# A chunked delta rule on one core: order of its preparation, size of its inverted blocks, memory map, and the order of terms behind the norms

## The chip, the cores and the metric

The kernel runs on one core of one Trainium2 chip. The metric is the time of one execution on the device in microseconds. Five engines work from queues of their own: TensorE (PE, matrix products into PSUM), VectorE (DVE), ScalarE (ACT), GpSimd (POOL) and SyncE (SP, which starts transfers). They meet at semaphores.

## The reference, cut to what is touched

The first block has a neighbourhood attention and, beside it, a gated delta rule in both directions over 512 tokens (256 of a context, 256 of the sequence); two layers of a second block follow. The delta rule is evaluated in chunks:

```python
def _gdn_chunked(q, k, v, g, beta, s0):
...
    lower = jnp.where(strict, jnp.einsum('bnhid,bnhjd->bnhij', kb, k) * decay, 0.0)
    a_mat = lower + jnp.eye(C, dtype=f32)
    rhs = jnp.concatenate([v * beta[..., None], kb * jnp.exp(gc)[..., None]], axis=-1)
    sol = lax.linalg.triangular_solve(a_mat, rhs, left_side=True, lower=True, unit_diagonal=True)
...
    def step(S, xs):
        qk_i, qd_i, kd_i, u_i, w_i, gt_i = xs
        v_new = u_i - jnp.einsum('bhck,bhkv->bhcv', w_i, S)
        o_i = jnp.einsum('bhck,bhkv->bhcv', qd_i, S) + jnp.einsum('bhij,bhjv->bhiv', qk_i, v_new)
        S = S * gt_i[..., None, None] + jnp.einsum('bhck,bhcv->bhkv', kd_i, v_new)
        return S, o_i
```

In the second block, three layer norms of each layer matter here: `y = (xf - mu) * lax.rsqrt(var + LN_EPS) * g + b` over 1024 features of 256 tokens.

## The kernel before, in words

**Projections.** Every large product is made of three: features and weights are each split in a high and a low part, and PE multiplies high by high, high by low and low by high. Weights come by DMA into a ring of four slots; ACT rounds a slot's high part out (`head`, L1552, two halves a slot, into one of ten early buffers that the table `first_buffer` names), DVE subtracts it (`part`, L2035, again two halves). A projection of 512 columns over 1024 features for two token tiles uses two slots and is 48 matmuls. The last eight ones in the first block are keys and values of the attention (`nak`, `nav`), two gates (`naz`, `dnz`) and four blocks of `g1` (`gate_blocks`). ACT empties a block of `g1` from PSUM with a sigmoid (`gate_block`, L1663), which needs a table other than the exponential of the decays (L1672).

**PSUM.** Its eight banks are given out in strict turn (`open_bank`): the n-th group of products waits until the group eight before it has been emptied (`bankN_empty`); readers wait for `bankN_full`.

**The delta rule.** Here a chunk has 128 tokens, four chunks per direction; both directions d and eight heads run side by side. For a chunk n: POOL makes a masked gate (`gm`, 128x1024) and scaled keys (`kb`, 128x512) for each d (`scaled`); PE sums the gates to decays (`decays`, 32 matmuls), transposes the keys (`scaled_keys`) and multiplies keys by keys (`key_products`, KK); ACT takes the exponential (`Et`) and empties the keys; DVE multiplies KK by it (`lower`, into `Lt`). ACT copies the diagonal blocks together (`compact`, 8 copies), DVE shuffles them into coefficients (`coefficients`), inverts 16x16 blocks in a chain of 30 small products (`invert`, each waiting for the one before) and spreads the result to 32x32 blocks (`X32`, `spread`). From there the inverse grows: first level (`first_level_in` on PE, ACT, `first_level_out`, DVE's `first_level`), second level to 64x64 (`X64`, `Xt`), last level to 128x128 (`last_level_in`, `last_level_out`). `values` multiplies the inverse by what is left of the values behind the state (`remainders`, `Rr`); `state_update`, `state_keys`, `state_queries` carry the state on; `chunk_outputs` closes a chunk.

**Order.** All four engines' orders are written out by hand. PE does `naz`, `dnz`, `g1_0`, then chunk 0's preparation and `g1_1`, chunk 1's around `g1_2`, chunk 0's levels among `g1_3`; then a loop over n does first level, values of n - 1, levels and state by turns. DVE's loop is state step, `lower(n + 1)`, `first_level(n)`, `coefficients`, `invert`, `spread`. POOL waits ahead of its steps for counters of DVE's progress (`na_ready`, `lo_sem(23)`, `X32`, `Lc`).

**Norms.** `layer_norm` on DVE ends with one step over 128x1024 (L2521) per token tile; then PE transposes the tile (`tile_features`), ACT and DVE make its high and low parts, and `features_gemm` multiplies them, with the terms in the order of its last twelve lines.

## Time and profile before

| what | us |
| --- | --- |
| median of 3 runs (lowest, highest) | 1704.97 (1704.33, 1705.43) |
| the profiled execution | 1702.96 |
| its span in the trace | 1701.2 |
| PE busy | 1651.2 |
| DVE busy | 1067.3 |
| ACT busy | 843.4 |
| POOL busy | 51.8 |

Places are given in us from the start of the span. The last product of `nav` ends near 171, `g1_0` begins at 196.1, `g1_3` ends near 261.5, the delta rule's last product near 361.3; behind it come attention, merging and, from about 420, the second block. A row of a timeline is a run of like instructions; in brackets stands how long the engine was idle ahead of it and what it waited for. Weight-bound stretches look different from the delta rule: matmuls of 128x512 follow each other every 0.23 us there, while the delta rule consists of hundreds of small ones between short waits.

### The profile page before, as it was taken

To read this page: it belongs to the slowest core of one execution; us is meant where nothing else is said; L and a number is where in the kernel's file an instruction comes from. 1 tells how busy PE (TensorE), PEld (TensorE's weight loads), DVE (VectorE), ACT (ScalarE), POOL (GpSimd) and SP (SyncE) were. 2 spreads that over 40 slices of the span, in tenths; PEclk is the share of its full clock that TensorE was granted. 3 is DMA by queue.
4 is the path that set the end of the run, shared out by engine and by line. 5 is a ranking of instruction groups with operands and counts; after the bars stand their busy time and mean duration, and the time that the engine had idled before them with its cause. 6 is when DMAs were issued, how large, how long until landed. Compare 5 with 4: busy or idle time off the path is not lost.

```text
span 1701.2 us, 24310 instructions
## 1 busy us (share of the span) xinstructions
PE 1651.2 (97%) x9920; PEld 1353.9 (80%) x9920; DVE 1067.3 (63%) x1599; ACT 843.4 (50%) x1241; POOL 51.8 (3%) x52
## 2 busy tenths in 40 slices
PE   6999998889999999999999999999999999999998
PEld 3878878876788887888878888788878888788886
DVE  3789677764655557546875545655565557865554
ACT  4444577553354435647454444544444546554442
POOL 0000133100000000000000000000000000000000
PEclk9999999999999999999999999999999999999999
DMA  9332421012565555534455555655555434555553
GB/s 364 149 148 100 173 76 28 28 51 99 205 252 183 189 191 198 191 114 174 155 209 183 193 177 198 243 176 195 176 195 199 172 126 160 184 198 185 186 186 111
DMA packets 41518, 285.79 MB, mean 168 GB/s; under 512 B 4416, under 2 KB 6592, under 8 KB 8000
## 3 DMA queue, kind: packets, MB, share of 16 engines
q1 hardware_dynamic: 39664, 270.71, 44.9%
q0 software_dynamic: 1744, 13.53, 2.0%
q8 instruction: 79, 1.29, 0.3%
q14 instruction: 31, 0.25, 0.0%
HBM read 283.17 MB, written 1.05 MB: 167 GB/s over the span
## 4 chain that ended last, share of the span: by engine, by line
PE 89%; DVE 5%; DMA 2%; ACT 2%; issue 2%; SPq 0%; POOL 0%; DVEq 0%; ACTq 0%; POOLq 0%
PE psum L433 86%; PE psum L436 3%; DMA ring<-stream 1%; DVE ring_lo L2035 1%; DVE arena L2029 1%; DMA arena<-stream 1%; DVE cst L2035 0%; DVE cst L2029 0%; DVE cst L2273 0%; ACT w_hi L1552 0%; DVE arena L2518 0%; DVE arena L2521 0%; ACT cst L1552 0%; ACT arena L1552 0%; DVE small L2418 0%
## 5 line engine op out<-in xcount | busy, mean ns | idle before, releaser
L2035 DVE TENSOR_TENSOR ring_lo<-ring,w_hi 128x1024 fp32r<-128x1024 f32 x416 | 489.1, 1222 | 233.1 <-ACT w_hi L1552 232.6
L1552 ACT ACTIVATE w_hi<-ring 128x1024 fp32r<-128x1024 f32 x416 | 415.6, 1053 | 289.7 <-DMA ring<-stream 233.5
L433 PE MATMUL psum<-w_hi,xT_hi 128*128 128x512 f32 (+1 forms) x1184 | 452.5, 391 | 3.8 <-ACT w_hi L1552 1.9
L433 PE MATMUL psum<-ring_lo,xT_hi 128*128 128x512 f32 (+1 forms) x1184 | 449.2, 387 | 2.5 <-DVE ring_lo L2035 2.5
L433 PE MATMUL psum<-w_hi,xT_lo 128*128 128x512 f32 (+1 forms) x1184 | 447.8, 387 | 0.0
L433 PEld LDWEIGHTS psum<-w_hi,xT_hi 128*128 128x128 f32 x1184 | 222.0, 188 | 49.7 <-issue 5.5
L433 PEld LDWEIGHTS psum<-ring_lo,xT_hi 128*128 128x128 f32 x1184 | 222.2, 188 | 48.3 <-DVE ring_lo L2035 5.1
L433 PEld LDWEIGHTS psum<-w_hi,xT_lo 128*128 128x128 f32 x1184 | 222.0, 188 | 45.4
L2029 DVE TENSOR_TENSOR arena<-psum,arena 128x256 f32<-128x256 f32 (+1 forms) x144 | 73.3, 519 | 147.6 <-ACT arena L1860 123.1
L1552 ACT ACTIVATE arena<-psum 128x512 f32<-128x512 f32 (+5 forms) x161 | 84.8, 555 | 144.7 <-PE psum L433 115.7
L433 PE MATMUL psum<-arena 32*32 32x32 f32 (+7 forms) x2088 | 126.6, 240 | 13.3 <-ACT cst L1552 3.8
L433 PE MATMUL psum<-w_hi,hfT_hi 128*128 128x512 f32 x352 | 137.8, 392 | 0.0
L433 PE MATMUL psum<-w_hi,hfT_lo 128*128 128x512 f32 x352 | 137.2, 390 | 0.0
L433 PE MATMUL psum<-ring_lo,hfT_hi 128*128 128x512 f32 x352 | 137.1, 389 | 0.0
L433 PEld LDWEIGHTS psum<-arena 32*32 32x32 f32 (+3 forms) x2088 | 113.3, 144 | 27.0 <-issue 17.1
L1860 ACT ACTIVATE arena<-psum 128x256 f32<-128x256 f32 x88 | 33.5, 383 | 168.2 <-PE psum L433 168.2
L436 PE MATMUL psum<-cst,arena 128*128 128x128 f32 (+1 forms) x676 | 94.7, 275 | 3.9 <-ACT arena L1825 1.7
L436 PEld LDWEIGHTS psum<-cst,arena 128*128 128x128 f32 (+1 forms) x676 | 79.2, 141 | 21.1 <-issue 3.2
L2035 DVE TENSOR_TENSOR ring_lo<-ring,w_hi_first 128x1024 fp32r<-128x1024 f32 x58 | 70.1, 1257 | 20.5 <-ACT w_hi_first L1552 20.2
L433 PEld LDWEIGHTS psum<-w_hi,hfT_lo 128*128 128x128 f32 x352 | 66.1, 188 | 13.8
L433 PEld LDWEIGHTS psum<-ring_lo,hfT_hi 128*128 128x128 f32 x352 | 66.1, 188 | 13.5
L433 PEld LDWEIGHTS psum<-w_hi,hfT_hi 128*128 128x128 f32 x352 | 66.1, 188 | 13.5
(251 smaller groups left out, 1801.8 us busy)
## 6 DMA issues: line engine op xcount, KB each, us to landing
ring<-stream SPq DMA_DIRECT2D x249, 1024.0 KB, 4.8
arena<-ln_params POOLq DMA_DIRECT2D x6, 1024.0 KB, 7.0
arena<-par POOLq DMA_DIRECT2D x2, 1858.0 KB, 10.5
arena<-stream SPq DMA_DIRECT2D x3, 1024.0 KB, 6.9
ring<-rpb_bands SPq DMA_DIRECT2D x4, 512.0 KB, 6.0
cst<-const POOLq DMA_DIRECT2D x1, 1728.0 KB, 7.7
arena<-x_in SPq DMA_DIRECT2D x1, 1024.0 KB, 5.2
arena<-ctx_in SPq DMA_DIRECT2D x1, 1024.0 KB, 8.9
```

Of the source, the lines that this page charges most:

```text
L433: owe(nc.tensor.matmul(o, lhsT, rhs, start=first, stop=last), sem)
L436: owe(nc.tensor.transpose(o, i, ident), sem)
L1552: return A(o, i, ACT.Copy)
L1860: A(hs[:, cb % 2, t, :], ps[:, 0:256], ACT.Silu).then_inc(S(f"silu{L}{f}"), 1)
L2029: return V_.tensor_tensor(o, a, b, ALU.mult)
L2035: return V_.tensor_tensor(o, a, b, ALU.subtract)
```

## The change

It changes four things.

1. The memory map: `sq`, `Xt`, `Lt`, `Et` and the early weight buffers move; the cleared 128x64 blocks `X64` go, and one half of `Et` for chunk 2 takes the free ring slot, so that the slot's next load waits for the outputs of chunk 2.
2. The preparation of chunks 0 to 2 is spread over six projections, `naz` to `g1_3`, instead of four.
3. Only 64x64 blocks are inverted. The last level is gone; the new values come in halves: the early 64 rows (`VE`), their coupling into the late ones (`VC`), which DVE subtracts (`late_remainders`), and the late rows (`VL`).
4. At three norms the last step is cut in two halves that PE can follow one by one, and in `features_gemm` the products of the second low part with tile 0 move behind the high products of tile 1.

All four hand-written orders are new, and POOL's waits are others. Cut to its core:

```diff
+        sq = carve(15360, 4, 1024)
 
...
-        Et = [[carve(at, 8, P) for at in pair] for pair in ((Z + 10240, Z + 11264), (Z + 14848, Z + 2048))]
...
+             [[carve(Z + 14848, 8, P), ring[:, free_slot:free_slot + 1024].rearrange("p (a b) -> p a b", b=P)],
+              [carve(Z + 4096 + 1024 * d, 8, P) for d in range(2)]]
...
-                high_low(0, second)
                 low_high(0, second)
                 high_high(1)
+                high_low(0, second, True)
...
-                    rest = Rr[d] if n else scaled_v(0, d)
-                    o, sem = open_bank(("VN", n, d))
-                    for h in range(8):
-                        mm(o[:, h * 64:(h + 1) * 64], Xt[d][:, h, :], rest[:, h * 64:(h + 1) * 64],
+                    moved(pe, ("Z5", n, d))
+                pe.wait_ge(S("Xt_early"), 2 * n + 2)
+                outs = [open_bank(("VE", n, d)) for d in range(2)]
+                for h in range(8):
+                    for d, (o, sem) in enumerate(outs):
+                        a = early[d]
+                        rest = Rr[d] if n else scaled_v(0, d)
+                        mm(o[a, h * 64:(h + 1) * 64], Xt[d][a, h, a], rest[a, h * 64:(h + 1) * 64],
+                           sem=sem if h == 7 else None)
...
+            def values_coupling(n):
+
+                pe.wait_ge(S("Xt_low"), 2 * n + 2)
+                for d in range(2):
...
+            def values_late(n):
+
+                pe.wait_ge(S("Xt_late"), 2 * n + 2)
+                for d in range(2):
+                    moved(pe, ("VC", n, d))
...
-            gate_blocks(0)(0, KD)
-            for t in range(4):
-                moved(pe, ("dkT", t))
             for d in range(2):
                 for half in range(2):
                     decays(0, d, half)
             scaled_keys(0)
-            steps = gate_blocks(1)
+            steps = in_steps("naz")
             steps(0, 4)
+            for t in range(4):
+                moved(pe, ("dkT", t))
             key_products(0)
             steps(4, KD)
-            steps = gate_blocks(2)
-            steps(0, 4)
+            in_steps("dnz")(0, KD)
             for d in range(2):
                 for half in range(2):
                     decays(1, d, half)
             scaled_keys(1)
+            steps = in_steps("g1_0")
+            steps(0, 4)
+            key_products(1)
             steps(4, KD)
-            key_products(1)
-            first_level_in(0)
-            steps = gate_blocks(3)
-            steps(0, 2)
-            first_level_out(0)
...
+            scaled_keys(2)
+            first_level_in(0)
+            steps = in_steps("g1_1")
+            steps(0, 3)
+            first_level_out(0)
+            steps(3, 6)
+            second_level_in(0)
+            steps(6, KD)
+            steps = in_steps("g1_2")
+            steps(0, 2)
+            second_level_out(0)
+            steps(2, 5)
             decays(2, 1, 0)
             decays(2, 1, 1)
...
+            steps(5, KD)
+            steps = in_steps("g1_3")
+            steps(0, 2)
+            key_products(2)
+            steps(2, KD)
+
+            first_level_in(1)
+            values_early(0)
+            queries()
+            first_level_out(1)
+            values_coupling(0)
+            decays(3, 0, 0)
+            decays(3, 0, 1)
+            second_level_in(1)
+            values_late(0)
+            decays(3, 1, 0)
+            decays(3, 1, 1)
+            scaled_keys(3)
+            second_level_out(1)
+            state_update(0)
+            key_products(3)
+            state_keys(1)
+
+            attention_keys((0, 1))
+            first_level_in(2)
+            values_early(1)
+            attention_keys((2, 3))
+            first_level_out(2)
+            values_coupling(1)
+            second_level_in(2)
+            values_late(1)
+            second_level_out(2)
+            state_update(1)
+            state_keys(2)
+            state_queries(2)
+
+            values_early(2)
+            values_coupling(2)
+            values_late(2)
+            query_products(2, 0)
+            first_level_in(3)
+            state_update(2)
+            query_products(2, 1)
+            first_level_out(3)
+            state_keys(3)
+            second_level_in(3)
+            state_queries(3)
+            second_level_out(3)
+            chunk_outputs(2)
+            query_products(3, 0)
+            values_early(3)
+            query_products(3, 1)
+            values_coupling(3)
+            attention_queries()
+            values_late(3)
             chunk_outputs(3)
...
                 if s == LT_SLOT:
-                    for d in range(2):
-                        summed(sp, ("Y6", 3, d))
+                    summed(sp, ("PO", 2, 1))
...
-            pool.wait_ge(S("na_ready"), 1)
-            summed(pool, ("dnz", 1))
+            summed(pool, ("nak", 3))
...
             scaled(0)
-            scaled(1)
             scaled_values(0)
             pool.wait_ge(S("vb"), 2)
             scaled_values(1)
-            lo, count = lo_sem(23)
-            pool.wait_ge(lo, count + 2)
+            scaled(1)
+            moved(pool, "gc")
             scaled(2)
-            moved(pool, "gc")
-            summed(pool, ("g1_3", 1))
+            for d in range(2):
+                for half in range(2):
+                    moved(pool, ("KK", 1, d, half))
             for d in range(2):
                 nc.gpsimd.memset(Xt[d], 0.0).then_inc(S("zeros"), 1)
-            pool.wait_ge(S("X32"), 4)
+            scaled(3)
+            summed(pool, ("g1_3", 1))
             decayed_keys(0)
-            scaled(3)
             whole_decays(1)
-            pool.wait_ge(S("Lc"), 24)
             for d in range(2):
-                summed(pool, ("VN", 0, d))
+                moved(pool, ("VC", 0, d))
             scaled_values(3)
             pool.wait_ge(S("vb"), 6)
             scaled_values(2)
-            pool.wait_ge(S("X32"), 6)
             decayed_keys(1)
-            pool.wait_ge(S("X32"), 8)
             decayed_keys(2)
             whole_decays(2)
-            for d in range(2):
-                summed(pool, ("Y6", 2, d))
+            pool.wait_ge(S("Xt_low"), 6)
...
+            chunk_decays(0, 0)
+            chunk_decays(0, 1)
+            scaled_keys(0)
+            act.wait_ge(S("hn"), 2)
+            A(nan2, nan_, ACT.Sqrt, bias=eps6, scale=1.0 / 64).then_inc(S("hn2"), 1)
+            head(17)
+            compacts(0)
+            gated_silu("naz", naz)
+            head(19)
+            gated_silu("dnz", dnz)
+            chunk_decays(1, 0)
+            chunk_decays(1, 1)
+            scaled_keys(1)
             head(20)
+            compacts(1)
+            gate_block(0)
             head(21)
-            gate_block(0)
...
-            part(21)
+            part(16)
             moved(dve, "gc")
             note(mul(bcum, beta, egc[:, :, 0:16]))
+            dve.wait_ge(S("hn2"), 2)
+            link(V_.reciprocal(nan2, nan2))
+            link(V_.tensor_scalar(nan2[:, 0:2, :], nan2[:, 0:2, :], DN_SCALE, None, ALU.mult))
+            attention_norms((0,), False)
+            part(17)
             lower(0)
-            part(22)
+            attention_norms((1, 2, 3), False)
             coefficients(0)
+            part(18)
+            invert(0, lambda: part(19))
+            spread(0)
+            attention_norms((4, 5), True)
+            part(20)
+            lower(1)
+            part(21)
+            coefficients(1)
...
+            spread(1)
+            part(24)
+            lower(2)
+            part(25)
+            coefficients(2)
+
+            def within_third():
+                first_level(1)
+                late_remainders(0)
+            invert(2, within_third)
+            spread(2)
+            lower(3)
+            state_values(1)
+            remainders(1)
+            first_level(2)
+            late_remainders(1)
...
                 link(V_.reciprocal(rst[:, t, 0:1], rst[:, t, 0:1]))
-                V_.scalar_tensor_tensor(xs, xs, rst[:, t, 0:1], lnp[:, 1, :], ALU.mult, ALU.add).then_inc(S(nxt), 1)
-                dve.wait_ge(S(nxt), t + 1)
+                for cb in range(2):
+                    half = slice(cb * 512, (cb + 1) * 512)
+                    V_.scalar_tensor_tensor(xs[:, half], xs[:, half], rst[:, t, 0:1], lnp[:, 1, half], ALU.mult, ALU.add)\
+                        .then_inc(S(nxt), 1)
+                dve.wait_ge(S(nxt), 2 * t + 2)
```

Where the instructions now stand, at the three places that the prediction speaks of. POOL, from the scaled values of the context (the row `x3` and the two behind it) to the clearing of `Xt` (MEMSET), before; the two rows of 128x1024 are the gates of chunk 2:

```order
L1441 TENSOR_TENSOR arena<-arena,small 128x512 x3
L1441 TENSOR_TENSOR arena<-arena,small 128x512 [waits vb]
L1441 TENSOR_TENSOR arena<-arena,small 128x512
L1441 TENSOR_TENSOR arena<-small,cst 128x1024 [waits bank7_full,bank2_full,bank6_full,w_lo_done]
L1441 TENSOR_TENSOR arena<-arena,small 128x512
L1441 TENSOR_TENSOR arena<-small,cst 128x1024 [waits bank3_full,bank1_full,bank0_full]
L1441 TENSOR_TENSOR arena<-arena,small 128x512
L1499 MEMSET arena 128x1024 [waits bank3_full,bank5_empty]
L1499 MEMSET arena 128x1024
```

And after, from the gates of chunk 1 on; the third and fourth rows of 128x1024 are those of chunk 2:

```order
L1448 TENSOR_TENSOR arena<-small,cst 128x1024 [waits bank6_full,bank3_full,bank2_full]
L1448 TENSOR_TENSOR arena<-arena,small 128x512
L1448 TENSOR_TENSOR arena<-small,cst 128x1024 [waits bank7_full,bank5_full,bank4_full]
L1448 TENSOR_TENSOR arena<-arena,small 128x512
L1448 TENSOR_TENSOR arena<-small,cst 128x1024 [waits bank1_full,bank4_full,bank0_full,bank1_empty]
L1448 TENSOR_TENSOR arena<-arena,small 128x512
L1448 TENSOR_TENSOR arena<-small,cst 128x1024 [waits bank5_full,bank3_full,bank2_full]
L1448 TENSOR_TENSOR arena<-arena,small 128x512
L1505 MEMSET arena 128x1024 [waits bank2_empty,bank3_empty,bank1_empty,bank0_empty]
L1505 MEMSET arena 128x1024
```

The gates of chunk 2 lose the wait for a low part (`w_lo_done`) and wait only for banks that PE fills.

ACT, from a high part to the sigmoids of a `g1` block, before (`cst<-arena` are the copies of chunk 0's compaction):

```order
L1552 ACTIVATE w_hi_first_55<-ring 128x1024 [waits slots_used,slot1_loaded]
L1552 ACTIVATE w_hi_first_55<-ring 128x1024
L1552 ACTIVATE cst<-arena 32x256 [waits bank1_empty,bank0_empty]
L1552 ACTIVATE cst<-arena 32x256 x3
L1552 ACTIVATE cst<-arena 32x256 [waits bank3_empty,bank2_empty]
L1552 ACTIVATE cst<-arena 32x256 x3
L1552 ACTIVATE w_hi_first_57<-ring 128x1024 [waits bank7_full,slot2_loaded]
L1552 ACTIVATE w_hi_first_57<-ring 128x1024
L1663 ACT_TABLE_LOAD
L1663 ACTIVATE arena<-psum 128x512 [waits bank6_full]
L1663 ACTIVATE arena<-psum 128x512 [waits bank7_full]
```

And after (the copies are those of chunk 1's compaction, the sigmoids those of `g1_0`):

```order
L1554 ACTIVATE w_hi_first_57<-ring 128x1024 [waits slots_used,slot3_loaded]
L1554 ACTIVATE w_hi_first_57<-ring 128x1024
L1554 ACTIVATE cst<-arena 32x256 [waits bank1_empty,bank0_empty]
L1554 ACTIVATE cst<-arena 32x256 x3
L1554 ACTIVATE cst<-arena 32x256 [waits bank3_empty,bank2_empty]
L1554 ACTIVATE cst<-arena 32x256 x3
L1668 ACT_TABLE_LOAD
L1668 ACTIVATE arena<-psum 128x512 [waits bank6_full]
L1668 ACTIVATE arena<-psum 128x512 [waits bank7_full]
L1554 ACTIVATE w_hi_first_55<-ring 128x1024 [waits bank7_full,slot0_loaded]
L1554 ACTIVATE w_hi_first_55<-ring 128x1024
```

In both a compaction stands ahead of the sigmoids; it is chunk 1's now, with the next high part behind the sigmoids and not ahead of them.

PE, keys of chunk 1 (L436) among the projections before, the last decays ahead of them and `g1_2` behind:

```order
L433 MATMUL psum<-cst,arena 128x128 [waits bank1_empty,gm]
L433 MATMUL psum<-cst,arena 128x128 x3
L436 MATMUL psum<-cst,arena 128x128 [waits bank2_empty,kb]
L436 MATMUL psum<-cst,arena 128x128 x3
L436 MATMUL psum<-cst,arena 128x128 [waits bank3_empty,kb]
L436 MATMUL psum<-cst,arena 128x128 x3
L433 MATMUL psum<-w_hi_first_57,hT_hi 128x512 [waits w_lo_done]
L433 MATMUL psum<-ring_lo,hT_hi 128x512
```

And after, keys of chunk 2 (L435), with the decays ahead of them and chunk 0's first level behind:

```order
L432 MATMUL psum<-masking 128x512 [waits outside,bank4_empty,gm]
L432 MATMUL psum<-cst,arena 128x128 x4
L432 MATMUL psum<-masking 128x512 [waits outside,bank5_empty,gm]
L432 MATMUL psum<-cst,arena 128x128 x4
L435 MATMUL psum<-cst,arena 128x128 [waits bank6_empty,kb]
L435 MATMUL psum<-cst,arena 128x128 x3
L435 MATMUL psum<-cst,arena 128x128 [waits bank7_empty,kb]
L435 MATMUL psum<-cst,arena 128x128 x3
L432 MATMUL psum<-arena 32x32 [waits bank1_empty,bank0_empty,X32]
```

The keys of chunk 2 have moved from behind the last level of chunk 0 to a place between `g1_0` and `g1_1`, where their banks 6 and 7 are those that `g1_0` filled.

## Rows read from the trace of the kernel before

**Rows 1.** The page, part 1: PE's busy time, share of the span, instructions.

```profile
PE 1651.2 (97%) x9920; PEld 1353.9 (80%) x9920; DVE 1067.3 (63%) x1599; ACT 843.4 (50%) x1241; POOL 51.8 (3%) x52
```

**Rows 2.** Windows: stretch, length, busy us of each engine, granted clock, DMA share, GB/s.

```profile
299.60:325.10 25.50, 23.27 (x628) 21.67 (x628) 21.68 (x70) 18.85 (x44) 2.30 (x3) 0.93 0.01 3
325.10:361.30 36.20, 33.85 (x747) 32.64 (x746) 18.58 (x29) 15.77 (x36) 5.40 (x5) 1.00 0.25 89
```

**Rows 3.** Timeline of PE: start us, us, engine, line, operation, tiles, shapes, count [idle <-releaser].

```profile
193.14 1.91 PE L436 MATMUL psum<-cst,arena 128*128 128x128 f32 x16
194.88 1.42 PE L433 MATMUL psum<-small,cst 128*128 128x32 f32 x12
...
207.15 3.73 PE L433 MATMUL psum<-cst,arena 128*128 128x128 f32 x32
210.72 1.04 PE L436 MATMUL psum<-cst,arena 128*128 128x128 f32 x8
...
241.40 2.06 PE L433 MATMUL psum<-arena 64*128 64x128 f32 x32 [0.78 <-ACT arena L1663]
...
243.76 1.29 PE L433 MATMUL psum<-arena 32*32 32x32 f32 x128 [0.30 <-DVE arena L2306]
```

**Rows 4.** Timeline of PE: a last-level step, what follows it, `values(2)` and the row behind.

```profile
319.84 0.24 PE L433 MATMUL psum<-arena 64*64 64x64 f32 x1 [0.77 <-ACT cst L1552]
...
320.92 0.66 PE L436 MATMUL psum<-cst,arena 128*128 128x128 f32 x4
...
329.63 3.95 PE L433 MATMUL psum<-arena 128*128 128x64 f32 x40 [1.28 <-DVE arena L2029]
...
333.40 0.24 PE L433 MATMUL psum<-cst,arena 32*32 32x32 f32 x8
```

**Rows 5.** Timeline of DVE: one turn, coefficients to `lower(3)`; 288.55 and 296.34 end a run of 30.

```profile
283.88 0.73 DVE L2261 STREAM_TRANSPOSE cst<-cst 128x256 f32<-128x256 f32 x2
...
288.55 0.27 DVE L2029 TENSOR_TENSOR cst<-cst 128x60 f32<-128x60 f32 x1
...
296.34 0.18 DVE L2035 TENSOR_TENSOR cst<-cst 128x16 f32<-128x16 f32 x1
...
297.29 1.43 DVE L2029 TENSOR_TENSOR arena<-cst 128x256 f32<-128x256 f32 x4
...
302.73 2.47 DVE L2029 TENSOR_TENSOR ring<-psum,arena 128x512 f32<-128x512 f32 x4
```

**Rows 6.** Timeline of DVE and of POOL, where both work, and a pair undisturbed (208.50).

```profile
203.29 4.51 DVE L2035 TENSOR_TENSOR ring_lo<-ring,w_hi_first 128x1024 fp32r<-128x1024 f32 x2 [2.51 <-ACT w_hi_first L1552]
...
208.50 2.36 DVE L2035 TENSOR_TENSOR ring_lo<-ring,w_hi_first 128x1024 fp32r<-128x1024 f32 x2 [0.70 <-ACT w_hi_first L1552]
...
250.76 0.75 DVE L2035 TENSOR_TENSOR arena<-arena,psum 128x256 f32<-128x256 f32 x2 [2.27 <-PE psum L433]
...
202.84 1.89 POOL L1441 TENSOR_TENSOR arena<-small,cst 128x1024 f32<-128x1024 f32 x1
204.70 2.02 POOL L1441 TENSOR_TENSOR arena<-arena,small 128x512 f32<-128x512 f32 x1
...
250.89 1.04 POOL L1441 TENSOR_TENSOR arena<-arena,small 128x512 f32<-128x512 f32 x1
```

**Rows 7.** Timeline of ACT: a gate's table load and sigmoids, the compaction behind `lower(3)`.

```profile
227.59 1.28 ACT L1663 ACT_TABLE_LOAD   x1
228.88 1.09 ACT L1663 ACTIVATE arena<-psum 128x512 f32<-128x512 f32 x2
...
304.10 3.49 ACT L1552 ACTIVATE cst<-ring 32x256 f32<-32x256 f32 x8 [2.58 <-DVE ring L2029]
```

**Rows 8.** Timeline of PE at the norm ahead of layer 0's mixer.

```profile
649.84 1.09 PE L436 MATMUL psum<-cst,arena 128*128 128x128 f32 x8 [0.36 <-DVE arena L2521]
...
652.29 0.73 PE L433 MATMUL psum<-ring_lo,xT_hi 128*128 128x512 f32 x2 [0.43 <-DVE ring_lo L2035]
```

**Rows 9.** Timeline of DVE there: the norm's last step of the second tile.

```profile
648.50 1.28 DVE L2521 SCALAR_TENSOR_TENSOR arena<-arena,small 128x1024 f32<-128x1024 f32 x1
```

376 lines of the change are left out of this document (144 added, 232 removed).

## Prediction

> **What bounds the kernel now.** I read the page's engine shares first. TensorE (PE) is busy for 97% of the span [rows 1], so nothing can be won that does not take PE work away or fill one of PE's gaps. The reader should then leave the mean and look at stretches: in the delta rule, 299.6 to 325.1 us, PE is busy 23.27 of 25.5 us at a mean granted clock of 0.93, and 33.85 of 36.2 us from there to the last product of the delta rule at 361.3 us [rows 2]. That the first of these lasts 25.5 us is not PE's doing: it is one turn of VectorE's (DVE's) serial chain for a chunk. The chain can be read from one turn: coefficients from 283.88, the 30 small products of the inversion from 288.55 to the last at 296.34, the spread from 297.29, the state steps behind it, the next `lower` at 302.73 to 305.2 [rows 5]. PE's 128x64 products of `values` lie in its shadow. So inside the delta rule PE work counts for little and the DVE chain for a lot; ahead of it, in the four last projections, PE work is all that counts, as long as nobody keeps PE waiting.
>
> **PE work removed.** `values` takes 329.63 to 333.40, 3.7 us of the 3.95 us row (8 of its 40 records are the next step's); each step of the last level takes 1.08 us, 319.84 to 320.92 [rows 4]. The change drops both last-level steps and `values` and 16 of the products of the second level (0.35 us), and adds three steps of 16 products of the last level's form, 3 x 1.08 us. Saved per chunk: 1.08 + 1.08 + 3.7 + 0.35 - 3.24 = 3.0 us, four times 12 us of PE work, nearly all of it inside the delta rule.
>
> **The preparation among the projections: PE's side.** The last of `nav` ends at 171.25 us, two projections of 10.95 us ahead of the row at 193.14 [rows 3]. From there I lay the new order end to end with the durations of rows 3 (starts of neighbours, since the modelled ends overlap): key transposes 1.75, sums 1.25, `decays(0)` 3.55, `kbT` 1.1, a projection 10.95 (from 196.14 after the sums to 207.15: 11.0), `KK` 2.0. PE starts `decays(1)` at 202.8, its keys at 206.4, `KK1` at 213.0, and stands ahead of the keys of chunk 2 (`kbT2`) at 222.3 us.
>
> **The same, DVE's side.** The lengths come from rows 5: `lower` 2.47, coefficients 283.88 to 288.2, 4.4, inversion to 297.29, 9.1 (4.35 of it ahead of the point where other work is put in, 14 of 30 products), spread 2.3; a pair of low halves is 2.36 [rows 6]; a norm pair I put at 1.45, two products of 512 columns where a low half has 1024. In the new order: `part(16)` cannot start before ScalarE (ACT) has evacuated the keys, taken the root and made half a high part, 182.6 us; then norms, `part(17)`, `lower(0)`, three norms, coefficients, `part(18)`: the inversion of chunk 0 starts at 203.4 and, with `part(19)` inside it, the spread, two norms, `part(20)` and `lower(1)`, ends at 225.1 us if nothing disturbs it.
>
> **What disturbs it: GpSimd (POOL).** POOL's steps per chunk are two products of 128x1024 (1.9 us each) and two of 128x512 (1.04 us). Before, they wait for counters that put them between DVE's inversions; the change takes these waits out, so that `scaled(2)` starts as soon as PE has written the first keys of chunk 1, about 207.2 us, in the middle of the inversion of chunk 0. What such a meeting costs is seen once: the pair of low halves at 203.29 took 4.51 us where 2.36 us is usual, while POOL's products at 202.84 and 204.70 ran, and the second of these took 2.02 us in place of 1.04 [rows 6]. Each engine waits for the other's whole instruction, in turn. A DVE product that reads PSUM (250.76, 0.75 us for two, beside POOL's 250.89) is not stretched [rows 6]. What no row shows is one of the inversion's small products (0.18 to 0.27 us, both inputs in SBUF) beside a POOL product: in this trace POOL rests or clears during all four inversions. Bounds: nothing, or POOL's whole product for each. I take the second, since the stretched rows have the same operation and the same two SBUF inputs; the chain is serial, so one product passes between two of POOL's, and 5.9 us of POOL cost 5.5 us of DVE. The Trainium skill ("SBUF — State Buffer", section "Who interferes with whom") gives a rule for it: a VectorE instruction with two SBUF inputs contends with a GpSimd instruction that reads SBUF, and whoever issues first has the shared port pair for the whole instruction. The stretched rows agree; by the rule size plays no part and the delta rule ends at +8.4 us (below), while on the rows alone the small products could go free, which gives -5.5 us. With 1.1 us more from `scaled(1)` on `part(16)`, `lower(1)` ends at 231.7 us.
>
> **Where PE pays.** `kbT2` needs the PSUM bank of `g1_0`, which ACT empties in `gate_block(0)`, and ACT's order now has the compaction of chunk 1 in front of it, which waits for `lower(1)`. In front of the old gate blocks stood at most a compaction whose input was long there. The last of a compaction's 8 copies ends 2.4 us behind `lower` (307.59 against 305.2, [rows 5, 7]), then come the table load 1.28 and the first of two sigmoids, 0.54 [rows 7]: 235.9 us with the collisions, 229.3 without. PE therefore stands 13.5 us (7.0 without) at a place where it had none. DVE in turn waits for the high part that ACT makes behind that gate, so the first level of chunk 0 ends at 250, `g1_3` at 281.4 us (274.5 without), against 261.5 before. Queued behind the waiting `kbT2` are the first level of chunk 0 and all of `g1_1`.
>
> **From there to the end.** With collisions: `decayed_keys(0)`, `whole(1)` start when `g1_3` is written and fall on the inversion of chunk 2 (3.9 us), the scaled values on its second half (4.0): the inverse of chunk 2 is there at 305.9. Then `lower(3)` 2.5, state values and remainders 2.6 (four steps of a `lower`'s quarter and a little), `VE1` 1.1, keys 1.0 and first level 1.3 on PE [rows 3, 4], first level 1.4, the new `late_remainders` (two PSUM reads, 0.62 each by a quarter of `lower`) 1.25, coefficients 4.4, inversion 9.1 with 2.6 inside it, `late_remainders` 1.25, spread 2.3: 30.8 us and 3.4 us of POOL's last keys, 340.1 us. This turn is longer than the 25.3 us of before, since `VE1` puts the remainders ahead of PE's first level and two steps are new. Behind it PE has 29.6 us left (36.2 before less 3.7 + 2.16 + 0.35 and what is moved ahead): 369.7 against 361.3, **+8.4 us**. Without collisions: the inverse of chunk 2 at 290.5, but `lower(3)` waits for `coupling_to_values(1)`, last in ACT's row of that turn, until 295.5; 326.1; 355.8, **-5.5 us**. So 18 us of collisions count 13.9, the rest falls into that wait.
>
> **Norms.** At the two-tile norms ahead of a features product PE stands 0.36 us behind DVE's last step and 0.43 us behind its low halves, these twice [rows 8]; the pattern comes three times (near 650, 1079 and 1269 us). Halving the 1.28 us step [rows 9] lets PE's first transposes go 0.6 us earlier, and the products with the second low part moved behind `high_high(1)` have 1.8 us more time: 1.1 of the 1.2 us each. **-3.3 us**. It costs DVE one more start, about 0.1 us, hidden.
>
> **At nothing:** the memory map and the table of buffers (the slot's load now waits for `PO(2,1)`, some 15 us ahead of the delta rule's last product, and the attention behind it needs no weights at first); the cleared 64-blocks, which fall away on idle DVE time.
>
> **Sum.** The profiled run took 1702.96 us, 2.0 under the median of 1704.97. 1702.96 + 8.4 - 3.3 = 1708.1; set against the median, 1710.
>
> **Rivals.** (A) The forecast, +5.1, if the inversion's small products are held. Chance 0.42; by the uncertainty of a hand-laid row, about 3.5 us on either side, 1706.5 to 1713.5.
> (B) *Faster.* The small products go free, or POOL's bursts land on coefficients and PSUM reads. Then -5.5 - 3.3 = -8.8, 1696. It decides once less than 5.4 us of the 13.9 remain (8.4 - 3.3 - 8.5 = -3.4). For it: 0.25 us instructions were never seen held. Against: two of two stretched kinds are that operation. Chance 0.25.
> (C) *About the same.* A burst is held only in part: the POOL starts hang on PE's progress, and a shift of 4 us puts `scaled(2)` on norms and low halves, which alternate in longer pieces, and `decayed_keys(0)` on the coefficients. Half of 13.9: 8.4 - 7 - 3.3 = -1.9, 1703; with a third gone 1705. Chance 0.20.
> (D) *Slower still.* A 13.5 us gap in dense PE work lowers the granted clock behind it. The mean of 0.93 in 299.6 to 325.1 [rows 2] is what a stretch of 0.07 x 25.5 x 2 = 3.6 us at 1.2 in place of 2.4 GHz would make, with PE idle 2.2 us in the same row; two more such stretches cost up to 1.8 us apiece, and with a second stall of `sli(0)` the time is 1714 to 1717. Chance 0.13.
>
> **How the numbers follow.** About 0.2%, 3.4 us, is what a measurement of this kernel can tell from no change: 1701.6 to 1708.4. Slower: D whole and A above its lower edge, 0.13 + 0.35 = 0.48. Same: the lower part of A, 0.07, and 0.17 of C, 0.24. Faster: B and the rest of C, 0.28. The range takes in B's value with a us to spare and D's lower half: 1695 to 1716. A's own range is 1706.5 to 1713.5.
>
> **What will show it.** In the new trace: a PE gap of 7 to 14 us near 222 us that ends on ACT's sigmoid; small products of the first inversion of 1 to 2 us between 207 and 214 us, beside POOL (A), or of 0.2 to 0.3 us (B); `g1_3` ending 13 to 20 us later than before; a chunk turn of 31 us or more between the third and the fourth inverse; no PE gap behind the halved norm step. The forecast is wrong if the small products keep their time, if PE passes `kbT2` without a stop, or if the delta rule ends ahead of 361 us.

## The result, and the profile after

The changed kernel takes **1717.96 us** (median, 1717.70 to 1719.23), the kernel before, run beside it, 1704.65 us (1703.52 to 1705.43): ratio **1.0076**, 95% interval 1.0063 to 1.0090, so 13 us slower. The forecast, 1710, had the sign; the time lies outside its range of 1695 to 1716. The profiled execution of the changed kernel took 1717.72 us (span 1715.7), that of before 1702.96 (1701.2).

| place, us from the start of the span | before | forecast | after |
| --- | --- | --- | --- |
| `g1_3` ends | 261.5 | 281.4 | 283.4 |
| spread of chunk 2 ends | 299.5 | 305.9 | 304.8 |
| spread of chunk 3 ends | 324.8 | 340.1 | 345.9 |
| end of the delta rule (first product of the attention) | 361.3 | 369.7 | 378.4 |
| from there to the next projection's first product | 73.6 | 73.6 | 71.9 |
| from that product to the last of the kernel | 1258.6 | 1255.3 | 1257.6 |

The three last differences are +17.1, -1.7 and -1.0 us: +14.4, and 0.4 behind the last product. The place of the loss is right, and up to the third spread so is its size. The missing 8.7 us at the end of the delta rule arise in the turn from the third spread to the fourth (41.1 us against 34.2) and behind it (32.6 us against 29.6), less the 1.1 us by which the third spread came early.

The page of the changed kernel, part 1, answers [rows 1]:

```profile
PE 1650.0 (96%) x9792; PEld 1352.9 (79%) x9792; DVE 1089.2 (63%) x1617; ACT 836.2 (49%) x1218; POOL 57.5 (3%) x52
```

PE's busy time is down by 1.2 us only, though some 12 us of work at full clock are gone: work at half clock counts double. The windows (columns as in [rows 2]) show where:

```profile
222.00:260.00 38.00, 23.50 (x471) 19.23 (x470) 29.85 (x75) 21.62 (x37) 5.72 (x4) 0.87 0.24 85
...
303.00:325.00 22.00, 16.96 (x523) 15.47 (x522) 11.27 (x28) 14.71 (x34) 2.35 (x2) 0.84 0.01 3
325.00:350.00 25.00, 16.23 (x260) 15.14 (x263) 20.99 (x60) 10.53 (x24) 4.84 (x5) 0.76 0.12 43
350.00:378.50 28.50, 26.90 (x634) 25.33 (x623) 14.27 (x25) 12.24 (x28) 0.00 (x0) 0.97 0.21 77
```

Against [rows 2] PE has become a waiting engine in this stage: 16.23 busy of 25 us ahead of the fourth spread, at a mean granted clock of 0.76.

**The collisions are there.** Timeline of DVE, then of POOL, in the inversion of chunk 0 (start us, us, engine, line, operation, tiles, shapes, count):

```profile
208.06 0.25 DVE L2042 TENSOR_TENSOR cst<-cst 128x88 f32<-128x88 f32 x1
208.35 1.85 DVE L2036 TENSOR_TENSOR cst<-cst 128x80 f32<-128x80 f32 x1
210.24 0.97 DVE L2042 TENSOR_TENSOR cst<-cst 128x80 f32<-128x80 f32 x1
211.24 1.81 DVE L2036 TENSOR_TENSOR cst<-cst 128x72 f32<-128x72 f32 x1
213.09 0.97 DVE L2042 TENSOR_TENSOR cst<-cst 128x72 f32<-128x72 f32 x1
...
208.21 1.90 POOL L1448 TENSOR_TENSOR arena<-small,cst 128x1024 f32<-128x1024 f32 x1 [21.71 <-PE psum L435]
210.06 1.05 POOL L1448 TENSOR_TENSOR arena<-arena,small 128x512 f32<-128x512 f32 x1
211.07 1.90 POOL L1448 TENSOR_TENSOR arena<-small,cst 128x1024 f32<-128x1024 f32 x1
212.93 1.04 POOL L1448 TENSOR_TENSOR arena<-arena,small 128x512 f32<-128x512 f32 x1
```

A product that takes 0.24 us alone lasts as long as the POOL product beside it: four of them cost 4.6 us more than alone. That is what [rows 6] could not show. Four such bursts stand in the trace, at 208, 283, 293 and 329 us. Two pairs of low halves are stretched as well, to 4.18 us at 183.39 and to 4.76 us at 236.85, where 2.36 us is usual; the second, which the forecast did not have, is followed by a wait of DVE for PE (7.32 us at 273.96) in which it can vanish.

**The stop at `kbT2`** (timeline of PE, and of ACT):

```profile
235.39 1.94 PE L435 MATMUL psum<-cst,arena 128*128 128x128 f32 x8 [11.58 <-ACT arena L1668]
...
229.85 3.49 ACT L1554 ACTIVATE cst<-arena 32x256 f32<-32x256 f32 x8 [11.40 <-DVE arena L2036]
233.35 1.28 ACT L1668 ACT_TABLE_LOAD   x1
234.65 1.09 ACT L1668 ACTIVATE arena<-psum 128x512 f32<-128x512 f32 x2
```

PE waits 11.6 us for the sigmoid; ahead of it stand the table load and the compaction of chunk 1, and ahead of that ACT waits for `lower(1)`.

**What the forecast had not carried.** DVE's third turn and what stands on DVE behind the fourth spread, ACT beside the third turn, then PE:

```profile
302.58 1.43 DVE L2036 TENSOR_TENSOR arena<-cst 128x256 f32<-128x256 f32 x4 [1.26 <-PE psum L432]
304.05 0.77 DVE L2311 STREAM_TRANSPOSE arena<-arena 128x256 f32<-128x256 f32 x2
309.51 2.48 DVE L2036 TENSOR_TENSOR arena<-psum,arena 128x512 f32<-128x512 f32 x4 [4.69 <-ACT arena L1554]
...
345.88 1.29 DVE L2036 TENSOR_TENSOR arena<-psum,small 128x512 f32<-128x512 f32 x2
...
294.40 0.60 ACT L1672 ACTIVATE arena<-psum 128x512 f32<-128x512 f32 x1 [4.96 <-PE psum L432]
...
306.55 1.56 ACT L1554 ACTIVATE sblk<-psum 64x256 f32<-64x256 f32 x4
308.14 1.28 ACT L1554 ACTIVATE arena<-arena 64x512 f32<-64x512 f32 x2
...
314.59 1.97 PE L432 MATMUL psum<-arena 64*64 64x64 f32 x32 [2.37 <-DVE arena L2042]
...
347.32 3.94 PE L432 MATMUL psum<-arena 64*128 64x128 f32 x144 [1.44 <-DVE arena L2036]
```

The spread waits 1.26 us for PE and is done at 304.8, but `lower(3)` starts at 309.51, behind `coupling_to_values(1)` (the copies at 308.14). `VE1` at 314.59 takes 1.97 us, not the 1.08 of [rows 4]. And behind the fourth spread PE starts with `query_products(2, 0)` at 347.32 (the row's first 16 products), not with `first_level_in(3)`, which has its input at 345.9. What PE waits for there is neither's input: the two banks that come next in turn hold the products that `state_outputs(2)` reads, and DVE empties them only behind the spread, from 345.88 to 347.17.

**The norms.** Timeline of PE at layer 0's mixer:

```profile
660.49 1.03 PE L435 MATMUL psum<-cst,arena 128*128 128x128 f32 x8
661.97 2.08 PE L432 MATMUL psum<-w_hi,xT_hi 128*128 128x512 f32 x8 [0.45 <-ACT xT_hi L1554]
```

Of the two gaps of [rows 8] the one behind the norm step is gone, and so is the one behind the low halves; one of 0.45 us behind the high half is left, which stood in the kernel before too (at 646.49).

### The profile page after: what moved, and what is told of

Same layout as the page of the kernel before. It is cut to its first block, busy times and chain, and to the rows that moved or that the text cites. A ratio compares the mean times of both kernels' runs of the same rounds, so it can differ in the third digit from the quotient of the medians.

```text
span 1715.7 us, 24044 instructions
## 1 busy us (share of the span) xinstructions
PE 1650.0 (96%) x9792; PEld 1352.9 (79%) x9792; DVE 1089.2 (63%) x1617; ACT 836.2 (49%) x1218; POOL 57.5 (3%) x52
## 3 DMA queue, kind: packets, MB, share of 16 engines
HBM read 283.17 MB, written 1.05 MB: 166 GB/s over the span
## 4 chain that ended last, share of the span: by engine, by line
PE 86%; DVE 8%; ACT 2%; issue 2%; DMA 2%; SPq 0%; DVEq 0%; ACTq 0%
PE psum L432 83%; PE psum L435 3%; DVE arena L2036 1%; DVE ring_lo L2042 1%; DMA ring<-stream 1%; ACT arena L1554 1%; DVE cst L2036 1%; DVE cst L2276 1%; DMA arena<-stream 1%; DVE cst L2042 1%; ACT w_hi L1554 0%; DVE arena L2559 0%; DVE arena L2042 0%; DVE small L2459 0%; DVE psum L2039 0%
## 5 line engine op out<-in xcount | busy, mean ns | idle before, releaser
L2036 DVE TENSOR_TENSOR arena<-psum,arena 128x256 f32<-128x256 f32 (+1 forms) x150 | 76.9, 525 | 142.7 <-ACT arena L1867 119.1
L432 PEld LDWEIGHTS psum<-arena 32*32 32x32 f32 (+4 forms) x2264 | 110.2, 152 | 34.8 <-issue 20.6
L435 PE MATMUL psum<-cst,arena 128*128 128x128 f32 (+1 forms) x676 | 96.6, 279 | 14.5 <-ACT arena L1668 11.6
L435 PEld LDWEIGHTS psum<-cst,arena 128*128 128x128 f32 (+1 forms) x676 | 81.2, 144 | 31.0 <-issue 14.9
L2042 DVE TENSOR_TENSOR ring_lo<-ring,w_hi_first 128x1024 fp32r<-128x1024 f32 x58 | 75.6, 1349 | 20.8 <-ACT w_hi_first L1554 20.6
```

Of the source, the lines that this page charges most:

```text
L432: owe(nc.tensor.matmul(o, lhsT, rhs, start=first, stop=last), sem)
L435: owe(nc.tensor.transpose(o, i, ident), sem)
L2036: return V_.tensor_tensor(o, a, b, ALU.mult)
L2042: return V_.tensor_tensor(o, a, b, ALU.subtract)
```

## Experiments

Ratios are to the kernel before, run beside each; the changed kernel's is 1.0076. "End" is the end of the delta rule in the profiled execution: 378.4 us in the changed kernel, 361.3 before.

**1. No collisions.** POOL's products from `scaled(2)` on become two clears each, of the same total length, which read nothing; the values that they would have made stay zero.

```diff
-            mul = lambda o, a, b: nc.gpsimd.tensor_tensor(o, a, b, ALU.mult)
+            def mul(o, a, b):
+                if clearing[0]:
+                    nc.gpsimd.memset(o, 0.0).then_inc(S("pool_clear"), 1)
...
+                    return nc.gpsimd.memset(o, 0.0)
+                return nc.gpsimd.tensor_tensor(o, a, b, ALU.mult)
```

> The changed kernel, with every product of GpSimd from the gates of chunk 2 on replaced by two clearings of the same tile, which together take as long but read nothing from SBUF. The gates, scaled keys, decayed keys, scaled values and whole decays from there on are left out, so those values are zero. Theory A (GpSimd's two-input products hold VectorE's small products): the small products of the first, third and fourth inversion keep 0.2 to 0.3 us; 4.7 us come back in the first inversion and with it at the first PE stop, 6 us in the third, 3 us in the fourth, of which some falls into the wait of lower(3): 10 us less than the changed kernel, about 1708. Rival (the hand-written order of ScalarE alone sets the time, and the collisions lie in waits): at most 3 us less, 1715 or more.

Ratio 1.0032 (1.0017 to 1.0048), end 369.3. Timeline of DVE and POOL at the place of the first burst:

```profile
208.16 0.24 DVE L2046 TENSOR_TENSOR cst<-cst 128x80 f32<-128x80 f32 x1
208.43 0.24 DVE L2052 TENSOR_TENSOR cst<-cst 128x80 f32<-128x80 f32 x1
...
207.99 0.95 POOL L1453 MEMSET arena<- 128x1024 f32 x1 [21.68 <-PE psum L435]
209.00 0.96 POOL L1456 MEMSET arena<- 128x1024 f32 x1
```

POOL is as long at work, but reads nothing, and no small product is stretched: the 1.85 us are the price of POOL's reads. Shown; worth 9.1 us at the end of the delta rule, 7.5 us by the ratios (10 expected). The Trainium skill ("SBUF — State Buffer", section "Who interferes with whom") says that a VectorE instruction with two SBUF inputs contends with a GpSimd instruction that reads SBUF, not with one that only writes it; both halves agree with these rows, 0.97 to 1.85 us beside products and 0.24 beside clears.

**2. The gate ahead of the compaction.**

```diff
             head(20)
-            compacts(1)
             gate_block(0)
             head(21)
+            compacts(1)
             first_level(0)
```

> The changed kernel, with gate_block(0) and the next high part ahead of the compaction of chunk 1 in ScalarE's order; all is computed. Theory A: PE's stop of 11.6 us at the keys of chunk 2 goes, but the first level of chunk 0 behind it still needs the banks that lower(1) empties at 230 to 231 us, so that 7 to 8 us come back there, VectorE's low part no longer waits 5.9 us, and g1_3 ends near 276 instead of 283.4: about 1710.5. Rival (the stop only moves one step on, since lower(1) was the true limit): PE resumes no earlier than 235, at most 2 us less, 1716.

Ratio 1.0032 (1.0019 to 1.0046), end 369.6. ACT's timeline, and the first row of PE's waits from 171 to 371 us (us in total, times, longest):

```profile
221.19 1.28 ACT L1668 ACTIVATE arena<-psum 128x512 f32<-128x512 f32 x2 [1.19 <-PE psum L432]
...
230.12 3.49 ACT L1554 ACTIVATE cst<-arena 32x256 f32<-32x256 f32 x8 [5.75 <-DVE arena L2036]
...
PE psum L432 <- DVE arena L2036: 7.8, 3, 5.2
```

The sigmoid comes at 221.2 instead of 234.65 and PE passes `kbT2`. Of the 11.6 us a stop of 5.2 us is left, one step further on: the first level of chunk 0 needs a bank that `lower(1)` still reads. A wait taken away uncovers the next one; the gain is 8.8 us and not 11.6.

**3. Both.**

> Both edits together: clearings in the place of GpSimd's products from the gates of chunk 2 on (these values are left out) and ScalarE's gate ahead of the compaction. Theory A: the two causes are separate, lower(1) ends 4.7 us earlier and PE hardly stops; about 18 us less than the changed kernel, 1700, and below the kernel before. Rival (one and the same stop, whichever of the two goes): no better than the better of the two alone, about 1708.

Ratio 1.0005 (0.9988 to 1.0022), end 362.8, 15.6 us earlier and 1.5 behind the kernel before. By the ratios 12 of the 13 us are back; 18 were expected. The stage behind took 79.3 us in this execution where the changed kernel takes 71.9; its window, from the end of the delta rule to the next projection, and the same stage of the changed kernel:

```profile
362.80:442.10 79.30, 74.57 (x350) 50.32 (x349) 44.14 (x96) 32.53 (x65) 0.00 (x0) 0.85 0.18 67
...
378.40:450.30 71.90, 65.23 (x350) 43.83 (x348) 43.95 (x96) 32.34 (x65) 0.00 (x0) 0.98 0.19 74
```

Collisions and gate together are 15.6 of the 17.1 us at the end of the delta rule. In the stage behind, the same 350 products run at a mean granted clock of 0.85 in place of 0.98, and 7.4 us are lost again in this execution.

**4. `coupling_to_values(1)` earlier.** The missing wait of the third turn, alone.

```diff
+            for d in range(2):
+                moved(act, ("VC", 0, d))
+            coupling_to_values(1)
             chunk_decays(3, 0)
             second_level_in(1)
...
             state(0)
-            coupling_to_values(1)
```

> The changed kernel with one step set elsewhere: ScalarE's coupling_to_values(1) ahead of its decays of chunk 3, behind the evacuation of VC(0), and not last in its turn. The order of the queries' products is as in the changed kernel. Theory (lower(3)'s wait for that copy made the turn from the third to the fourth spread 41.1 us where the hand-laid row had 34.2; in the run with both order changes the turn was 34.8, and what it gained was lost behind it, since VectorE's query_factors(2, 0) stood behind first_level(3)): turn 34.5 to 35.5, 32.5 us from the last spread to the first product of the attention as in the changed kernel, which puts the end of the delta rule at 372 to 373.5 us instead of 378.4, and the median at 1711.5 to 1713.5. Rival (the query products' place had shortened the turn, or the slow clock gives it back): turn 38 us or more, delta end above 376, 1716 or more.

Ratio 1.0044 (1.0030 to 1.0059), median 1711.80, end 373.0, the turn 35.2 us: the theory's numbers. Timeline of DVE and of PE:

```profile
305.37 2.48 DVE L2038 TENSOR_TENSOR arena<-psum,arena 128x512 f32<-128x512 f32 x4 [0.63 <-PE psum L432]
...
314.55 1.15 PE L432 MATMUL psum<-arena 64*64 64x64 f32 x32
```

`lower(3)` starts right behind the spread: 5.9 us in the turn from one wait of 4.7 and what hung on it. The half-clock stretch at 314 us is gone too (0.82 was the mean granted clock of the changed kernel's turn, 0.90 is that of this one), and how much of the 5.9 us is the clock's is not separated. The wait of 4.7 us is not the collisions': in experiment 1, where POOL's products are gone and the copy is last as well, it is as long:

```profile
302.58 2.48 DVE L2046 TENSOR_TENSOR arena<-psum,arena 128x512 f32<-128x512 f32 x4 [4.70 <-ACT arena L1564]
```

There as in the changed kernel the spread ahead of it had itself waited for PE (2.99 and 1.26 us), so that both ends of the wait hang on PE. Where POOL stretches that spread instead (to 2.28 and 2.68 us for 1.43, experiments 2 and 9), the wait shrinks to 3.71 and 1.97 us.

**5. That, and the queries' products behind `first_level_in(3)`.** On DVE `query_factors(2, 0)` went behind `first_level(3)` as well.

```diff
-            query_products(2, 0)
             first_level_in(3)
+            query_products(2, 0)
...
-            query_factors(2, 0)
             first_level(3)
+            query_factors(2, 0)
```

> The changed kernel with two steps set elsewhere in the hand-written orders: ScalarE's coupling_to_values(1) ahead of its decays of chunk 3 (behind the evacuation of VC(0)) in place of last in its turn, and TensorE's query_products(2, 0) behind first_level_in(3), with VectorE's query_factors(2, 0) behind its first_level(3). Theory (two waits in the turn from the third to the fourth inverse, which the forecast had not carried: lower(3) behind coupling_to_values(1), and the first level of chunk 3 behind query_products): lower(3) starts near 304.9 instead of 309.51 us, the remainders then wait for the keys behind state(0) and gain only 2 to 2.5 us; first_level_in(3) starts when the spread is written and gains 2.5 to 3.4 us; the delta rule ends near 373 instead of 378.4 us, the median near 1713. Rival (the turn is set by the slow clock and by VectorE's chain, the waits only fill what is slack): delta end within 1.5 us of 378.4, 1716 to 1718.

Ratio 1.0094 (1.0079 to 1.0110), end 379.3: a miss. The turn shrank to 34.8 us, but from the last spread to the end it is now 37.2 us. DVE:

```profile
354.62 0.75 DVE L2044 TENSOR_TENSOR arena<-arena,psum 128x256 f32<-128x256 f32 x2 [11.21 <-PE psum L432]
```

`first_level(3)` waits for PE's `first_level_out(3)`, and `query_factors(2, 0)`, which had its input long before, now stands behind it. PE in turn stopped 2.1 us at 356.8 for DVE. The clock may have the rest of what was lost: its mean is 0.85 in these 37.2 us and 0.91 in the 32.6 us of the changed kernel. The first product behind the spread starts 1.4 us after the spread's end in either order, since the first two banks that PE opens there, for `query_products(2, 0)` or for `first_level_in(3)`, are those that `state_outputs(2)` empties, DVE's step behind the spread (342.12 to 343.40 here, PE goes on at 343.55). So PE's order was not the loss. `state_outputs(2)` ahead of the spread was not tried.

**6. Gate and coupling together**, nothing left out; and the same kernel once more, on another chip.

> The changed kernel with two steps set elsewhere on ScalarE: gate_block(0) and head(21) ahead of compacts(1), and coupling_to_values(1) ahead of its decays of chunk 3. GpSimd's steps are as in the changed kernel, so the collisions stay. Theory (the two orders add up: 8.8 us of the first alone and 6 of the second): delta end at 363 to 364.5 us, 14 us ahead of the changed kernel and 2 to 3 behind the kernel before, median 1704 to 1706.5. Rival (as in the run with the first order and no collisions, the clock falls in the attention and gives back 5 us): the same delta end, the attention stage 77 us or more, 1708 to 1711.

> The same kernel as in the run before (gate and coupling moved), on the chip of the run with the busy waits, to compare with it: 1709 to 1711 by its earlier median, with executions between 1703 and 1712. If the time of an execution follows its mean granted clock, the executions at 0.990 or more are under 1706 and those at 0.985 or less above 1709.

Ratios 1.0026 (1.0015 to 1.0037) and 1.0018 (1.0006 to 1.0029): 8 to 10 us of the 13 given back, 13 expected from experiments 2 and 4. The two profiled executions differ by 9.1 us (1703.22 and 1712.34); the ends, 365.8 and 369.5, both come behind the 363 to 364.5 expected. A window of the attention in the first, then in the second, each from 4.5 us behind the end of the delta rule:

```profile
370.30:384.30 14.00, 10.81 (x88) 9.04 (x87) 11.89 (x30) 9.91 (x20) 0.00 (x0) 1.00 0.00 0
...
374.00:388.00 14.00, 14.00 (x65) 12.12 (x66) 10.26 (x24) 6.25 (x16) 0.00 (x0) 0.51 0.00 0
```

The same place of the program, at 2.4 GHz in one and at 1.2 GHz in the other, with PE busy for all 14 us of the second and through fewer products. The expectation on the mean clock held in the main: at 0.990 and above 1705.5 us and less, at 0.985 and below 1709.5 and more (but one at 0.986 took 1712.2 and one at 0.988 1704.6).

**7. POOL held back again.** Waits for the spreads of chunks 0, 2 and 3 and for the first-level products of chunk 1, alone.

```diff
+            pool.wait_ge(S("X32"), 2)
             scaled(2)
...
+            summed(pool, ("Y4", 1, 0))
             decayed_keys(0)
...
+            pool.wait_ge(S("X32"), 6)
             scaled_values(3)
...
+            pool.wait_ge(S("X32"), 8)
             decayed_keys(2)
```

> The changed kernel with nothing but GpSimd's steps held back, as in the run before; all products made. Theory (the collisions are what the missing waits cost, and the first run that took GpSimd's reads away is right in size): TensorE's stop at kbT2 ends near 230 instead of 235.4 us, g1_3 near 277.5, the delta rule ends near 369 instead of 378.4, median 1709 to 1711. Rival (the waits themselves cost what they save, since keys and values come later): delta end above 374, 1714 or more.

Ratio 1.0077 (1.0055 to 1.0098), median 1718.04, end 373.0 in the profiled execution (1712.91): no gain in the median. DVE and PE:

```profile
218.63 2.27 DVE L2040 TENSOR_TENSOR arena<-arena,pr 128x512 f32<-128x512 f32 x1
220.83 1.53 DVE L2040 TENSOR_TENSOR arena<-arena,small 128x512 f32<-128x512 f32 x1
222.39 2.27 DVE L2040 TENSOR_TENSOR arena<-arena,pr 128x512 f32<-128x512 f32 x1
...
234.68 1.94 PE L435 MATMUL psum<-cst,arena 128*128 128x128 f32 x8 [11.69 <-ACT arena L1672]
```

Out of the inversion, `scaled(2)` falls on the norms ahead of `lower(1)`, products that take 0.69 us alone; the stop at `kbT2` is as long as ever. From the inversion to the end of `lower(1)` DVE has little but that step's reads of PSUM (2.5 us) and 1.5 us of the spread's transposes that takes no pair from SBUF, and POOL needs 5.9 us: there a wait only chooses the victim.

**8. All of it** (gate, both order changes of experiment 5, POOL held back).

> The changed kernel with all that the runs so far point to, and nothing left out: gate_block(0) and head(21) ahead of compacts(1) on ScalarE; the two order changes of the run before; and GpSimd's steps held back again: scaled(2) behind the spread of chunk 0, decayed_keys(0) and whole_decays(1) behind the first level products of chunk 1, scaled_values(3) behind the spread of chunk 2, decayed_keys(2) behind the spread of chunk 3. Theory A (collisions, the gate and the two waits make the whole loss): no small product of an inversion over 0.5 us, the delta rule ends near 358 us, 20 us ahead of the changed kernel's 378.4 and 3 ahead of the kernel before; with the norms' 3 us the median is near 1699 to 1701. Rival (the slow clock takes most of a gain back in the attention behind): delta end near 358 as well, but the stage behind longer by 5 us and the median 1703 to 1706.

Ratio 1.0025 (1.0013 to 1.0037), end 367.9 where 358 was expected. Four small products were still stretched (0.96 to 0.98 us, from 278.5 us), `scaled(2)` fell on the norms as in experiment 7, and the order of experiment 5 was in it, with its stop of 2.1 us on PE (at 346.9): the last spread is done at 332.7, the end follows 35.2 us later. No variant of the changed kernel here beats the kernel before.

**9. PE kept busy in the stop.** The first half of `g1_0` is made three times: 11 us more of PE work ahead of `kbT2`, same sums.

```diff
-            steps(0, 4)
+            steps(0, 4, True)
             key_products(1)
-            steps(4, KD)
+            steps(0, 4, True)
+            steps(0, KD)
```

> The changed kernel with TensorE work put into its stop ahead of kbT2: the products of the first half of g1_0 are made three times, the last time as part of the whole sum, so 11 us more of TensorE work and the same sums. Theory (the stop costs clock as well as time: TensorE runs at half its clock in 235 to 240 us and again behind later gaps): the stretch at half clock behind the stop goes, g1_3 ends about 2.5 us earlier (281 instead of 283.4 us), the delta rule near 376, and the median is 1715 to 1716 in spite of 11 us more work. Rival (the granted clock falls for another reason, or the first half clock stretch is not on the path): g1_3 ends at 283.4 us or up to 1 us later, 1718 to 1719.

Ratio 1.0086 (1.0072 to 1.0100); `g1_3` ends 2.8 us later than in the changed kernel, against the theory, the end comes at 378.2. DVE's `lower(1)` and PE's `kbT2`:

```profile
230.72 2.48 DVE L2038 TENSOR_TENSOR arena<-psum,arena 128x512 f32<-128x512 f32 x4
...
237.64 1.94 PE L435 MATMUL psum<-cst,arena 128*128 128x128 f32 x8 [2.94 <-ACT arena L1670]
```

The filler did not outlast the stop, of which 2.9 us are left; it put off what the stop waits for. ACT's next high part waits for PE's products until 227.35 (216.44 in the changed kernel), DVE's low part for that, and `lower(1)` starts at 230.72 and not at 228.47. From `g1_3` to the end it then took 92.0 us in place of 95.0, at a mean granted clock of 0.93 in place of 0.86; between 160 and 480 us 24 us are at half clock in place of 41. The clock is worth some 3 us there; the reason is argued, not shown.

**10. PE kept busy in five small waits** of the kernel of experiment 6: with transposes, then with products.

```diff
+            def busy(o, count):
+                for _ in range(count):
+                    tr(o[:, 0:P], ident)
...
+                busy(outs[0][0], {0: 6, 2: 6}.get(n, 0))
                 pe.wait_ge(S("Xt_low"), 2 * n + 2)
```

> The kernel of the run before (gate and coupling moved) with TensorE kept at work in five of its waits: transposes of the identity into the bank that the step opens anyway, overwritten by it: 6 ahead of second_level_in(2), 6 each ahead of values_coupling(0) and (2), 9 ahead of values_late(2), 7 ahead of state_keys(2), 34 more in all at 0.21 us each, in waits of 1.4 to 2.2 us. Theory (the granted clock falls to 1.2 GHz when TensorE stops for one to two us in this stretch, and the half-clock stretches at 283 to 287, 310 to 314, 320 to 325 and 331 to 339 us are part of the loss): these stretches go in good part, from 23.9 us between 160 and 480 us to under 14; the delta rule ends 2 to 4 us earlier, 362 to 364 us, in spite of more work; the median, if the attention's clock follows the same history, goes to 1706 or less. Rival (the clock falls for another reason, or the path there is VectorE's and ScalarE's alone): as much time at half clock, delta end at 365.8 to 368 us since some of the transposes stand in the way, 1710 to 1712.

> As the run with the busy waits, but the 34 instructions put into the five waits are products (identity by ones, 128x128) in place of transposes. [...] Rival (these waits are not what the clock hangs on): half-clock time and median as in the run with transposes, 24 to 41 us and 1708 to 1710.

Ratios 1.0027 (1.0017 to 1.0037) and 1.0033 (1.0021 to 1.0044), against 1.0018 and 1.0026 without: nothing won. Windows of the kernel without (second execution of experiment 6), with transposes, with products:

```profile
240.00:370.00 130.00, 113.13 (x2370) 100.23 (x2370) 91.26 (x221) 73.71 (x148) 18.71 (x17) 0.92 0.20 59
370.00:450.00 80.00, 73.88 (x369) 51.14 (x366) 48.45 (x101) 33.20 (x65) 0.00 (x0) 0.91 0.21 79
...
240.00:370.00 130.00, 114.97 (x2300) 101.94 (x2291) 90.97 (x215) 73.78 (x148) 18.80 (x17) 0.95 0.20 59
370.00:450.00 80.00, 73.14 (x372) 50.44 (x370) 48.19 (x100) 33.45 (x66) 0.00 (x0) 0.94 0.22 79
...
240.00:370.00 130.00, 117.20 (x2334) 104.21 (x2321) 91.49 (x215) 73.76 (x148) 18.84 (x17) 0.97 0.20 59
370.00:450.00 80.00, 75.26 (x347) 50.90 (x344) 45.29 (x98) 33.20 (x65) 0.00 (x0) 0.85 0.19 71
```

The clock rises in the delta rule, from 0.92 to 0.95 and 0.97, and the end hardly comes earlier for it (368.8 and 368.3 us against 369.5, and 365.8 in the first execution of experiment 6). In the attention it is 0.94 and 0.85 against 0.91, so that between 160 and 480 us 34 us are at half clock with transposes and 41 with products, against 41 and 24 in the two executions without. That the small waits cost the clock that matters is not borne out.

**11. The norms alone**, on the kernel before (part 4 of the change).

> The kernel before, with only the fourth part of the change: the norm's last step in two halves and the products of the second low part behind the high products of tile 1. Theory A: the three stops behind VectorE go at three norms, 1.2 us each, 3.3 to 3.6 us less than before: 1701.2. Rival (the later order of terms makes PE wait at another step, or PE's gap is given back at the next weights): no change, 1704.7.

Ratio 0.9993 (0.9983 to 1.0003): nearer to the rival, and not told from nothing. The stretch from the next projection's first product to the last product, 1258.6 us before, tells more. Where none of it is at half clock it took 1254.2 and 1254.3 us (experiment 10, transposes, and experiment 8), so 4.3 to 4.4 us are there. With one stretch of 3.4 us at half clock it took 1255.8 to 1255.9 (experiments 1, 4 and the first execution of 6), and 1257.4 to 1257.7 in the nine others that have this part of the change, the changed kernel and this experiment among them: in these nine 6.8 us near 770 us are at half clock. The one profiled execution of the kernel before has no such stretch there. Whether the new order of terms brings it is not shown.

## Why the prediction was wrong, point by point

- **What bounds the kernel**: right. A chunk's turn is DVE's chain, and in the projections PE's waits count.
- **Hand-laid preparation**: right within 1.5 us. `scaled(2)` starts at 208.2 (forecast 207.2), `lower(1)` ends at 231.0 (231.7), PE waits until 235.4 (235.9).
- **Collisions**: right in mechanism and nearly in size, 4.6 us in the first inversion (5.5), about 3 per burst later (3.9, 4.0, 3.4). Rival B, small products that go free, is excluded; so is C, a burst held only in part.
- **The stop at `kbT2`**: 11.6 us (13.5). Experiment 2 shows the order of `compacts(1)` and `gate_block(0)` as its cause.
- **The turn**: wrong. The failed sentence is "the rest falls into that wait": with collisions, `lower(3)`'s wait for `coupling_to_values(1)` was to vanish, since DVE comes later. But ACT comes later as well: its row of that turn hangs on the same late `g1_3` and on PE (4.96 us of waiting at 294.40). `lower(3)` waited 4.7 us, and as long in experiment 1, without the collisions: in the changed kernel nothing of them falls into that wait, since the third spread hangs on PE too. Experiment 4 sets the price at 5.9 us in the turn, 34.2 forecast, 35.2 measured without the wait, 41.1 with it; its end comes 5.4 us earlier.
- **The tail**: mis-sized. 29.6 us were counted from `first_level_in(3)`, and from there it takes 29.1; but PE has 1.4 us of waiting (for `state_outputs(2)`, which empties its banks) and 2 us of `query_products(2, 0)` ahead of it, so it is 32.6 from the spread.
- **Norms**: right in mechanism; -3.3 forecast, -4.3 to -4.4 where the clock holds, -1.0 in the profiled execution, with 6.8 us at half clock (experiment 11). No run shows what the 4.3 us have beyond the waits of [rows 8].
- **Not in the sum**: the attention stage, 1.7 us shorter in the profiled execution, and in others up to 5.7 us longer than before.
- **Rivals and range**: the time is that of D's upper end, 1714 to 1717 and a us beyond. D's mechanism was there in part: 41 us at half clock between 160 and 480 us where before has 10, no second stall of `sli(0)` (PE waits 0.7 us for `second_level_in(0)`, at 251.1), and the wait of `lower(3)` instead. The range cut D in half, and gave no room to a wait that the row had dropped by argument; A's 3.5 us on either side were too little for a turn of which no row existed.
- **What stays open**: collisions, gate and coupling give 9.1, 8.8 and 5.4 us singly at the end of the delta rule, more than the 17.1 us lost. No run has all three taken out, so that the changed order would then be ahead of the order before is not shown.

## What to carry to other kernels

When a chain is moved later, a wait on another engine does not vanish unless that engine's row is laid out anew as well: both may hang on the same late event. Where VectorE's products take both inputs from SBUF, count every meeting with a GpSimd product as GpSimd's full duration, and give the meetings to operations that kept their time here (PSUM reads, 0.75 us in [rows 6]; transposes, 0.73 us at 283.88 in [rows 5], beside POOL's four products from 283.33). A repair is worth what the next wait behind it leaves: 11.6 us of stop gave 8.8, and two repairs worth 13 gave 8 to 10.
